# Query chunks in two parts, two gate chunks among the keys, two weight buffers in a dead set

## The chip, the cores and the metric

One Trainium2 chip, eight cores. Each core takes 64 tokens of the prompt and one sampled token (65 rows) through the whole layer; nothing passes between cores. The time is device microseconds of the slowest core. A profile shows one execution, here of core 5.

## What is computed

One decoder layer, all in float32:

```
xn = RMSNorm(x);  [q|k|v|glu|gates] = xn @ w_in
A = dilated attention(q, k, v) @ w_attn_out          # 3 groups x 8 heads x 64
C = silu(LayerNorm(dwconv31(GLU(glu)))) @ w_conv_out
h = x + (sigmoid(gA)*A + sigmoid(gC)*C) @ w_o
y = h + relu(RMSNorm(h) @ w1)^2 @ w2                 # hidden 4096
```

## The kernel before, in words

All weights come as 76 chunks of 1 MB (128 x 2048 float32), and the list ORDER says which chunk is used when: eight GLU chunks, six query chunks (Q), twelve key/value chunks (KV), eight gate chunks, then the output projections of convolution and attention, w_o, and 32 chunks of the feed-forward. The program of every engine runs over this list by hand; nothing is planned at run time.

SP issues the load of chunk c (`load`, L441) into one of five buffers w_raw, a sixth from chunk 31 on (it lies in the low part of a set of x that the last chunk using it, KV 9, leaves dead). Before the load SP waits until the chunk that held the buffer has been read. One after another from chunk 12 on, 29 copies of cache rows from memory to memory are issued behind the loads.

A GLU chunk is used as it is, as float32 weights. A chunk that is_split names is made into two parts first: ScalarE writes w_high (`split_high`, L738, three buffers), VectorE w_low = w_raw - w_high (`split_low`, L946, two buffers). TensorE then runs three products in place of one: high x high, high x low, low x high. For a KV chunk these are 48 matmuls of 258 columns, for a row chunk (gates, outputs, feed-forward) 12 of 512. In the kernel before, Q chunks too are used as float32 weights (`q_chunk`, L554).

ScalarE and VectorE go through the chunks in steps. Step e begins when TensorE has finished chunk e: first the chunk's own work (`jobs`), then ScalarE splits chunk e+3 and VectorE chunk e+2, then the rest (`later`); on ScalarE a KV step has `later` ahead of the split. So what an engine does in step e delays the part that TensorE needs two or three chunks on. In `later` of the steps in CONV_SUM_AT, VectorE makes one tile of the convolution (two products, L1156, and a sum, L1159); eight such tiles are needed.

Between the chunks TensorE has short work: k_mean and v_t (in the middle of the chunk after each KV chunk), transposes of the queries (q_t), scores, transposes of probabilities, pv and s_pv. After the last KV chunk the tail of the attention and the end of the convolution branch run beside the gates: ScalarE loads the sigmoid table and makes the gates and c_act, then c_high, VectorE c_low, for which the first CONV chunk waits.

Of the kernel before, what the change touches and what calls it, by code (L numbers as in the profile page):

```python
# [18 lines left out]
F32 = mybir.dt.float32  # L19
F32R = mybir.dt.float32r  # L20
# [5 lines left out]
P = 128  # L26
# [50 lines left out]
ORDER = [(GLU, n, 0) for n in range(5)]  # L77
ORDER += [(Q, 0, 0), (Q, 0, 1), (GLU, 5, 0), (Q, 1, 0), (GLU, 6, 0), (Q, 1, 1), (GLU, 7, 0), (Q, 2, 0), (KV, 0, 0), (Q, 2, 1)]
ORDER += [(KV, 1, 0), (GATE, 0, 0), (KV, 2, 0), (GATE, 0, 1)]
ORDER += [(KV, _j, 0) for _j in range(3, PAIRS * G)]  # L80
ORDER += [(GATE, n, half) for n in range(1, 4) for half in range(2)]
ORDER += [(CONV, 0, 0), (CONV, 0, 1), (CONV, 1, 0), (ATTN, 0, 0), (CONV, 1, 1), (ATTN, 1, 0)]
# [9 lines left out]
KV_END = KV_AT[-1]  # L92
SPLIT_INDEX = [sum(kind not in (GLU, Q) for kind, _, _ in ORDER[:c]) for c in range(CHUNKS)]

# [41 lines left out]
AMID[S_PV_AT + 2] += [("s_pv", 3)]  # L136
GATE_AT = S_SCORES_AT + 1
MERGED_T_AT = (AT[CONV, 1, 1], AT[MERGE, 0, 0])
# [19 lines left out]
COPY_AT = 12  # L158
CONV_SUM_AT = [4, 5, 6, 8, 9, 10, 12, 14]
assert len(set(CONV_SUM_AT)) == KT  # L160
# [4 lines left out]

RAW_MORE = (31,)

# [18 lines left out]
def is_split(c):  # L186
    return ORDER[c][0] not in (GLU, Q)


def build_step(nc, weights, xt, x_own, consts, norm1_gain, params, q_gain, cache_k, cache_v, state, y, k_out, v_out, u_out,  # L190
               k_copy, v_copy, state_copy):
    ctx = ExitStack()
    with ctx:
# [97 lines left out]
        RAW_END = at2  # L291
        a_tok, at2 = place("a_tok", [ROWS, D], F32, X0)
        c_tok, at2 = place("c_tok", [ROWS, D], F32, at2)
        x_sq, at2 = place("x_sq", [P, KT, XC], F32, QT0)
# [12 lines left out]
        assert at2 <= XN_END  # L307
        hid_high, at2 = place("hid_high", [P, D_FF // P, ROWS], F32R, X0)
        hid, at2 = place("hid", [ROWS, 2, HALF], F32, at2)
        hid_sq, at2 = place("hid_sq", [ROWS, 2, HALF], F32, at2)  # L310
        assert at2 <= X0 + 4 * 2 * KT * XC
        hid_low, at2 = place("hid_low", [P, D_FF // P, ROWS], F32R, RAW_END)
        assert at2 <= X_END
# [115 lines left out]
        def _(sp):  # L429
            def load(c):  # L430
                b, _, held = RAW_BUFFER[c]

                if held is not None:
                    if is_split(held):
                        sp.wait_ge(low_done, SPLIT_INDEX[held] + 1)
                    else:
                        sp.wait_ge(chunk_done, held + 1)
                elif b == RAW:

                    sp.wait_ge(chunk_done, KV_AT[(PAIRS - 1) * G] + 1)  # L440
                sp.dma_start(raw[b][:, :], weights[c]).then_inc(raw_full[b], 16)  # L441
# [40 lines left out]
        def _(pe):  # L482
# [37 lines left out]
            def kv_chunk(c, j):  # L520

                x_set = int(j % G > 0)
                s = SPLIT_INDEX[c]
                w_high, w_low = by_tile(high[s % HIGH]), by_tile(low[s % LOW])
                pe.wait_ge(high_done, s + 1)
                for tile in range(2):
# [9 lines left out]
                    if tile == 0:  # L536
# [3 lines left out]
            x_own_high, x_own_low = (x[:, 1, :, OWN_AT:OWN_AT + ROWS] for x in (x_high, x_low))  # L540
            operands = {CONV: (c_high, c_low), GATE: (x_own_high, x_own_low),
                        ATTN: (attn_high, attn_low), MERGE: (m_high, m_low), FF1: (h_high, h_low), FF2: (hid_high, hid_low)}

            def q_chunk(c, n, half):

                b, fill, _ = RAW_BUFFER[c]
                w = by_row(raw[b])
                out, k0 = acc(Q, n)[0:ROWS, :], 4 * half
                if half == 0:
                    open_acc(Q, n)  # L550
                pe.wait_ge(x_norm, 2 * KT)
                pe.wait_ge(raw_full[b], 16 * fill)
                for k in range(4):
                    mm = pe.matmul(out, xn[:, 1, k0 + k, OWN_AT:OWN_AT + ROWS], w[:, k, :], start=half == 0 and k == 0,  # L554
                                   stop=half == 1 and k == 3)
                    if k == 1:
                        amid(c)
                mm.then_inc(chunk_done, 1)

            def row_chunk(c, kind, n, half):  # L560
# [4 lines left out]

                ready, value = {CONV: (c_low_done, 1), GATE: (x_low_done, 2), ATTN: (attn_low_done, 1),
                                MERGE: (m_low_done, half + 1), FF1: (h_low_done, half + 1), FF2: (hid_low_done, n + 1)}[kind]
# [139 lines left out]
            for c, (kind, n, half) in enumerate(ORDER):  # L707
                if kind == GLU:
                    glu_chunk(c, n)
                elif kind == KV:  # L710
                    kv_chunk(c, n)
                elif kind == Q:
                    q_chunk(c, n, half)
                else:
                    row_chunk(c, kind, n, half)
                behind(c)
# [3 lines left out]
        def _(act):  # L720
# [41 lines left out]
            def jobs(e):  # L762
# [48 lines left out]
                if kind == GATE and half == 1:  # L811
# [41 lines left out]
            def later(e):  # L853
# [21 lines left out]
                if e == GATE_AT:  # L875
                    act.preload_act_table_set(SIGMOID)
                    act.wait_ge(gate_in, 2)
                    act.activation(gate_0[:, :, :], gate_0[:, :, :], ACT.Sigmoid).then_inc(gate_done, 1)
                if e == CONV_ACT_AT:
                    act.wait_ge(c_gain, 2)  # L880
                    act.activation(c_act[:, :, :], c_tiles, ACT.Sigmoid).then_inc(c_sig, 1)
                if e == CONV_ACT_AT + 1:
                    act.wait_ge(c_act_done, 1)
                    act.activation(c_high[:, :, :], c_act[:, :, :], ACT.Copy).then_inc(c_high_done, 1)
                if e == AT[CONV, 0, 0]:
# [52 lines left out]
        def _(dve):  # L938
# [34 lines left out]
            def jobs(e):  # L973
# [65 lines left out]
                if kind == ATTN:  # L1039
                    dve.wait_ge(*gate_ready(0, n))  # L1040
                    cols = slice(n * HALF, (n + 1) * HALF)
                    dve.tensor_tensor(a_tok[:, cols], acc(ATTN, n)[0:ROWS, :], gates[n][:, 0, :], ALU.mult).then_inc(a_gated, 1)
                    if n == 0:
                        merge(0)
# [50 lines left out]
            def later(e):  # L1095
# [31 lines left out]
                if e == CONV_ACT_AT:  # L1127
# [252 lines left out]
```

## Time and profile before

| | before |
|---|---|
| median of 3 runs (lowest, highest) | 338.58 us (338.08, 339.51) |
| the profiled execution | 341.51 us |
| its span on core 5, the slowest | 339.7 us |
| TensorE busy | 313.7 us, 92% |
| VectorE busy | 240.8 us, 71% |
| ScalarE busy | 190.2 us, 56% |
| moved by DMA | 92.65 MB, 273 GB/s over the span |

The page's 40 slices show where an engine or the DMA goes quiet, its waits who released whom. TensorE's busy time counts a pipelined matmul longer than it holds the engine, so here chunks are measured from the start of one to the start of the next. The chunk numbers c0 to c75 are places in ORDER.

### The profile page before, as it was taken

To read this page: it belongs to the slowest core of one execution; us is meant where nothing else is said; L and a number is where in the kernel's file an instruction comes from. 1 tells how busy PE (TensorE), PEld (TensorE's weight loads), DVE (VectorE), ACT (ScalarE), POOL (GpSimd) and SP (SyncE) were. 2 spreads that over 40 slices of the span, in tenths; PEclk is the share of its full clock that TensorE was granted. 3 is DMA by queue.
4 is the path that set the end of the run, shared out by engine and by line. 5 is a ranking of instruction groups with operands and counts; after the bars stand their busy time and mean duration, and the time that the engine had idled before them with its cause. 6 is when DMAs were issued, how large, how long until landed. Compare 5 with 4: busy or idle time off the path is not lost.

```text
span 339.7 us, 4636 instructions; the slowest of 8 cores (334.9 to 339.7 us)
## 1 busy us (share of the span) xinstructions
PE 313.7 (92%) x1787; PEld 228.9 (67%) x1787; DVE 240.8 (71%) x229; ACT 190.2 (56%) x231; POOL 20.1 (6%) x32
## 2 busy tenths in 40 slices
PE   0897999999699999999999999997899999998986
PEld 0797857767478999999987675543456655654543
DVE  1564799996995456364466569976797987777775
ACT  3224410346255456456467597555599976777751
POOL 2000030033002002002202000000000000000000
PEclk9997999999979999999999999999699999999999
DMA  5999998999999999652999999999999999999951
GB/s 120 312 312 332 331 326 283 294 277 283 270 269 289 244 252 264 180 159 84 231 269 247 228 260 276 292 314 342 334 326 341 341 300 352 334 327 342 335 208 31
DMA packets 16479, 92.65 MB, mean 273 GB/s; under 512 B 2278, under 2 KB 4647, under 8 KB 6474
## 3 DMA queue, kind: packets, MB, share of 16 engines
q1 hardware_dynamic: 14844, 89.47, 86.9%
q10 hardware_dynamic: 1102, 1.76, 2.4%
q0 software_dynamic: 512, 1.13, 1.1%
q8 instruction: 14, 0.23, 0.3%
q14 instruction: 7, 0.06, 0.1%
HBM read 91.22 MB, written 8.06 MB: 292 GB/s over the span
## 4 chain that ended last, share of the span: by engine, by line
PE 42%; DMA 25%; DVE 15%; issue 7%; ACT 7%; SPq 3%; DVEq 0%; ACTq 0%
DMA w_raw<-weights 13%; DMA w_raw_x_low<-weights 8%; PE ps L535 6%; PE ps L530 6%; PE ps L531 6%; PE ps L583 5%; DVE w_low L946 5%; DVE prod L1156 5%; PE ps L578 5%; PE ps L579 5%; DMA xn<-xt 4%; ACT w_high L738 2%; PE ps L617 2%; PE ps L697 2%; DVE c_all L1159 1%
## 5 line engine op out<-in xcount | busy, mean ns | idle before, releaser
L946 DVE TENSOR_TENSOR w_low<-w_raw,w_high 128x2048 fp32r<-128x2048 f32 x54 | 123.4, 2290 | 17.1 <-ACT w_high L738 9.5
L738 ACT ACTIVATE w_high<-w_raw 128x2048 fp32r<-128x2048 f32 x54 | 103.1, 1912 | 23.3 <-DMA w_raw<-weights 20.4
L530 PE MATMUL ps<-x_high,w_high 128*128 128x258 f32 x192 | 49.7, 296 | 0.0
L531 PE MATMUL ps<-x_low,w_high 128*128 128x258 f32 x192 | 47.3, 283 | 0.0
L530 PEld LDWEIGHTS ps<-x_high,w_high 128*128 128x128 f32 x192 | 36.4, 189 | 0.8 <-issue 0.6
L531 PEld LDWEIGHTS ps<-x_low,w_high 128*128 128x128 f32 x192 | 36.4, 189 | 0.6 <-issue 0.5
L515 PEld LDWEIGHTS ps<-xn,w_raw 128*128 128x128 f32 x224 | 32.5, 197 | 2.4 <-issue 1.6
L515 PE MATMUL ps<-xn,w_raw 128*128 128x158 f32 x224 | 33.5, 309 | 0.1
L742 ACT ACTIVATE rstd<-ps,stat 128x258 f32<-128x258 f32 x14 | 6.7, 479 | 42.5 <-PE ps L617 35.4
L578 PE MATMUL ps<-w_high,h_high 128*65 128x512 f32 x64 | 26.4, 413 | 3.1 <-DVE h_low L950 3.1
L535 PE MATMUL ps<-x_high,w_low 128*128 128x258 f32 x192 | 27.1, 284 | 0.3 <-DVE w_low L946 0.3
L579 PE MATMUL ps<-w_high,h_low 128*65 128x512 f32 x64 | 26.1, 408 | 0.0
L578 PE MATMUL ps<-w_high,hid_high 128*65 128x512 f32 x64 | 25.2, 394 | 0.0
L579 PE MATMUL ps<-w_high,hid_low 128*65 128x512 f32 x64 | 25.1, 392 | 0.0
L535 PEld LDWEIGHTS ps<-x_high,w_low 128*128 128x128 f32 x192 | 24.8, 189 | 0.5 <-DVE w_low L946 0.5
L554 PE MATMUL ps<-w_raw,xn 128*65 128x512 f32 x48 | 21.6, 592 | 0.0
L946 DVE TENSOR_TENSOR w_low<-w_raw_x_low,w_high 128x2048 fp32r<-128x2048 f32 x8 | 18.3, 2283 | 2.7 <-ACT w_high L738 2.5
L583 PE MATMUL ps<-w_low,h_high 128*65 128x512 f32 x64 | 18.3, 409 | 1.1 <-DVE w_low L946 1.1
L1156 DVE TENSOR_TENSOR prod<-u,par 128x1024 f32<-128x1024 f32 (+1 forms) x16 | 19.0, 1226 | 0.1
L738 ACT ACTIVATE w_high<-w_raw_x_low 128x2048 fp32r<-128x2048 f32 x8 | 15.4, 1920 | 6.0 <-DMA w_raw_x_low<-weights 6.0
L583 PE MATMUL ps<-w_low,hid_high 128*65 128x512 f32 x64 | 17.5, 396 | 1.1 <-DVE w_low L946 1.1
L1159 DVE TENSOR_REDUCE c_all<-prod 128x64 f32<-128x1984 f32 x8 | 17.8, 2220 | 0.3
(171 smaller groups left out, 431.6 us busy)
## 6 DMA issues: line engine op xcount, KB each, us to landing
w_raw<-weights SPq DMA_DIRECT2D x67, 1024.0 KB, 12.9
w_raw_x_low<-weights SPq DMA_DIRECT2D x8, 1024.0 KB, 13.6
xn<-xt SPq DMA_DIRECT2D x4, 516.0 KB, 10.4
k_copy<-cache_k SPq DMA_DIRECT2D x8, 256.0 KB, 10.3
v_copy<-cache_v SPq DMA_DIRECT2D x8, 256.0 KB, 13.4
k_copy<-cache_k SPq DMA_DIRECT2D x4, 255.5 KB, 9.8
v_copy<-cache_v SPq DMA_DIRECT2D x4, 255.5 KB, 12.6
w_raw<-weights SPq DMA_DIRECT2D x2, 256.0 KB, 8.5
```

The costliest lines, as they stand in the source:

```text
L515: mm = pe.matmul(acc(GLU, n, tile)[:, 0:GLU_N], w[:, k, tile, :], x, start=k == 0, stop=k == KT - 1)
L530: pe.matmul(out, w_high[:, k, tile, :], x_high[:, x_set, k, :], start=k == 0, stop=False)
L531: pe.matmul(out, w_high[:, k, tile, :], x_low[:, x_set, k, :], start=False, stop=False)
L535: mm = pe.matmul(out, w_low[:, k, tile, :], x_high[:, x_set, k, :], start=False, stop=k == KT - 1)
L554: mm = pe.matmul(out, xn[:, 1, k0 + k, OWN_AT:OWN_AT + ROWS], w[:, k, :], start=half == 0 and k == 0, stop=half == 1 and k == 3)
L578: pe.matmul(out, rows_high[:, k0 + k, :], w_high[:, k, :], start=first and k == 0, stop=False)
L579: pe.matmul(out, rows_low[:, k0 + k, :], w_high[:, k, :], start=False, stop=False)
L583: mm = pe.matmul(out, rows_high[:, k0 + k, :], w_low[:, k, :], start=False, stop=last and k == 3)
L738: act.activation(high[s % HIGH][:, :], raw[b][:, :], ACT.Copy).then_inc(high_done, 1)
L946: dve.tensor_tensor(low[s % LOW][:, :], raw[RAW_BUFFER[c][0]][:, :], high[s % HIGH][:, :].bitcast(F32), ALU.subtract).then_inc(low_done, 1)
L1156: dve.tensor_tensor(prod[:, :, t0:t0 + taps], windows(u[:, t, u0:u0 + OWN], taps), by_tap, ALU.mult).then_inc(prod_done, 1)
L1159: dve.tensor_reduce(c_tiles[:, t, 0:OWN], prod[:, :, :], AX.X, ALU.add).then_inc(conv_sum, 1)
```

## The change

The order from c5 on becomes: GLU 5, Q, GLU 6, Q, GLU 7, Q, then KV 0, Q, KV 1, Q, KV 2, Q, KV 3, gate, KV 4, gate, KV 5, KV 6, gate, KV 7, gate, KV 8 to 11, four gates, and CONV as before at c34. KV 0 moves from c13 to c11, KV 11 from c27 to c29.

Q chunks are split like the others and run through row_chunk. The convolution tiles move from steps 4, 5, 6, 8, 9, 10, 12, 14 to 5, 7, 8, 9, 10, 12, 17, 19. A seventh buffer joins; both extra ones start at c33 and c34, after KV 9. Behind the last KV chunk ScalarE's steps of table, gates and c_act run in one stretch, and c_low follows in VectorE's same step. Some tensors change their places: hid, hid_sq, c_tok; a_tok is dropped.

```diff
-ORDER += [(Q, 0, 0), (Q, 0, 1), (GLU, 5, 0), (Q, 1, 0), (GLU, 6, 0), (Q, 1, 1), (GLU, 7, 0), (Q, 2, 0), (KV, 0, 0), (Q, 2, 1)]
-ORDER += [(KV, 1, 0), (GATE, 0, 0), (KV, 2, 0), (GATE, 0, 1)]
-ORDER += [(KV, _j, 0) for _j in range(3, PAIRS * G)]
-ORDER += [(GATE, n, half) for n in range(1, 4) for half in range(2)]
+_between = [(Q, 0, 0), (Q, 0, 1), (Q, 1, 0), (Q, 1, 1), (Q, 2, 0), (Q, 2, 1), (GATE, 0, 0), (GATE, 0, 1)]
+for _n in range(5, KT):
+    ORDER += [(GLU, _n, 0)] + _between[_n - 5:_n - 4]
+for _j in range(PAIRS * G):
+    ORDER += [(KV, _j, 0)] + _between[_j + 3:_j + 4] + {6: [(GATE, 1, 0)], 7: [(GATE, 1, 1)]}.get(_j, [])
+ORDER += [(GATE, n, half) for n in range(2, 4) for half in range(2)]
...
-GATE_AT = S_SCORES_AT + 1
+GATE_AT = CONV_ACT_AT
...
-CONV_SUM_AT = [4, 5, 6, 8, 9, 10, 12, 14]
+CONV_SUM_AT = [5, 7, 8, 9, 10, 12, 17, 19]
...
-RAW_MORE = (31,)
+RAW_MORE = (33, 34)
...
 def is_split(c):
-    return ORDER[c][0] not in (GLU, Q)
+    return ORDER[c][0] != GLU
...
+        raw[RAW + 1], X_SET_END = place("w_raw_x_high", [P, CHUNK], F32, X0)
...
-                elif b == RAW:
+                elif b >= RAW:
                     sp.wait_ge(chunk_done, KV_AT[(PAIRS - 1) * G] + 1)
...
                 if e == GATE_AT:
                     act.preload_act_table_set(SIGMOID)
+                    act.wait_ge(c_gain, 2)
+                    act.activation(c_act[:, :, :], c_tiles, ACT.Sigmoid).then_inc(c_sig, 1)
+
+                    out_of_acc(gate_1[:, 0, :], (GATE, 2), ACT.Sigmoid, gate_in)
+                    act.wait_ge(c_act_done, 1)
+                    act.activation(c_high[:, :, :], c_act[:, :, :], ACT.Copy).then_inc(c_high_done, 1)
                     act.wait_ge(gate_in, 2)
                     act.activation(gate_0[:, :, :], gate_0[:, :, :], ACT.Sigmoid).then_inc(gate_done, 1)
-                if e == CONV_ACT_AT:
-                    act.wait_ge(c_gain, 2)
-                    act.activation(c_act[:, :, :], c_tiles, ACT.Sigmoid).then_inc(c_sig, 1)
-                if e == CONV_ACT_AT + 1:
-                    act.wait_ge(c_act_done, 1)
-                    act.activation(c_high[:, :, :], c_act[:, :, :], ACT.Copy).then_inc(c_high_done, 1)
```

## Rows read from the trace of the kernel before

**Rows 1.** Stretches: TensorE, its weight loads, VectorE, ScalarE, GpSimd busy (instructions), clock, DMA share, GB/s.
```profile
41.20:71.30 30.10, 30.10 (x139) 18.65 (x137) 29.76 (x26) 6.46 (x10) 2.87 (x2) 1.00 0.97 302
71.30:98.00 26.70, 22.50 (x138) 17.14 (x137) 23.86 (x27) 11.95 (x18) 5.97 (x4) 0.94 0.98 273
98.00:222.30 124.30, 123.89 (x872) 104.80 (x871) 76.15 (x89) 76.37 (x108) 9.58 (x19) 1.00 0.88 236
130.00:160.00 30.00, 29.78 (x233) 28.36 (x232) 15.92 (x23) 17.60 (x32) 3.42 (x8) 1.00 0.58 166
222.30:239.40 17.10, 12.90 (x57) 6.45 (x56) 12.07 (x11) 10.44 (x8) 0.00 (x0) 0.95 1.00 333
305.00:336.50 31.50, 29.23 (x126) 15.81 (x124) 23.93 (x14) 19.05 (x13) 0.00 (x0) 1.00 0.73 250
```

**Rows 2.** TensorE in order of time, start and us: Q, GLU and KV chunks.
```profile
60.09 3.60 PE L554 MATMUL ps<-w_raw,xn 128*65 128x512 f32 x8
63.52 4.46 PE L515 MATMUL ps<-xn,w_raw 128*128 128x158 f32 x32
67.82 3.60 PE L554 MATMUL ps<-w_raw,xn 128*65 128x512 f32 x8
...
107.14 0.28 PE L530 MATMUL ps<-x_high,w_high 128*128 128x258 f32 x1
...
112.89 0.28 PE L530 MATMUL ps<-x_high,w_high 128*128 128x258 f32 x1
```

**Rows 3.** VectorE in order of time: a convolution tile, a split, a tile beside GpSimd.
```profile
66.60 2.28 DVE L1156 TENSOR_TENSOR prod<-u,par 128x1024 f32<-128x1024 f32 x2
...
71.05 0.31 DVE L971 TENSOR_TENSOR u<-ps,glu_sig 128x158 f32<-128x158 f32 x1
71.28 2.28 DVE L946 TENSOR_TENSOR w_low<-w_raw,w_high 128x2048 fp32r<-128x2048 f32 x1
...
73.69 2.82 DVE L1156 TENSOR_TENSOR prod<-u,par 128x1024 f32<-128x1024 f32 x2
```

**Rows 4.** TensorE stalled in the query stage, and the clock of the stretch after it (columns of rows 1).
```profile
94.25 1.15 PE L617 MATMUL ps<-sq,cst 128*128 128x258 f32 x2 [3.60 <-DVE s_q L1015]
...
94.25:98.00 3.75, 3.75 (x13) 2.31 (x14) 3.66 (x6) 2.53 (x4) 0.00 (x0) 0.54 0.91 260
```

**Rows 5.** SP: its waits (us in total, times, longest), and loads of c31 and c34.
```profile
SPq L441 <- DVE w_low L946: 190.2, 54, 9.7
...
158.51 0.33 SPq L441 DMA_DIRECT2D w_raw_x_low<-weights  x1
...
172.81 0.33 SPq L441 DMA_DIRECT2D w_raw<-weights  x1
```

**Rows 6.** ScalarE ahead of CONV, and the first CONV matmul on TensorE.
```profile
168.11 2.19 ACTq L728 DMA_DIRECT2D cache_rows<-cache_v  x3
190.38 0.59 ACT L819 ACTIVATE cache_rows<-ps 3x512 f32<-3x512 f32 x1 [4.19 <-DMA cache_rows<-cache_v]
196.04 1.28 ACT L876 ACT_TABLE_LOAD   x1
...
205.23 0.45 PE L578 MATMUL ps<-w_high,c_high 128*65 128x512 f32 x1 [0.19 <-DVE c_low L950]
```

**Rows 7.** ScalarE and TensorE from w_o on; the TensorE rows begin c44, c45, c66.
```profile
236.68 1.91 ACT L738 ACTIVATE w_high<-w_raw 128x2048 fp32r<-128x2048 f32 x1 [1.49 <-DMA w_raw<-weights]
238.50 0.41 ACT L851 ACTIVATE h_high<-h_gain 128x260 fp32r<-128x260 f32 x1
239.42 0.69 PE L578 MATMUL ps<-w_high,h_high 128*65 128x512 f32 x1 [3.08 <-DVE h_low L950]
...
244.80 0.42 PE L578 MATMUL ps<-w_high,h_high 128*65 128x512 f32 x1
...
304.96 0.41 PE L578 MATMUL ps<-w_high,h_high 128*65 128x512 f32 x1
```

More of the change, by code:

```diff
@@ L92 @@
 KV_END = KV_AT[-1]
-SPLIT_INDEX = [sum(kind not in (GLU, Q) for kind, _, _ in ORDER[:c]) for c in range(CHUNKS)]
+SPLIT_INDEX = [sum(kind != GLU for kind, _, _ in ORDER[:c]) for c in range(CHUNKS)]
 ACC = {}
@@ L136 @@
 AMID[S_PV_AT + 2] += [("s_pv", 3)]
-GATE_AT = S_SCORES_AT + 1
+GATE_AT = CONV_ACT_AT
+assert GATE_AT > S_SCORES_AT and GATE_AT > AT[GATE, 2, 1] and GATE_AT < AT[GATE, 3, 1]
 MERGED_T_AT = (AT[CONV, 1, 1], AT[MERGE, 0, 0])
@@ L291, in build_step @@
         RAW_END = at2
-        a_tok, at2 = place("a_tok", [ROWS, D], F32, X0)
-        c_tok, at2 = place("c_tok", [ROWS, D], F32, at2)
+        raw[RAW + 1], X_SET_END = place("w_raw_x_high", [P, CHUNK], F32, X0)
+        c_tok, at2 = place("c_tok", [ROWS, D], F32, KT0)
+        assert at2 <= KC0
         x_sq, at2 = place("x_sq", [P, KT, XC], F32, QT0)
@@ L307, in build_step @@
         assert at2 <= XN_END
-        hid_high, at2 = place("hid_high", [P, D_FF // P, ROWS], F32R, X0)
-        hid, at2 = place("hid", [ROWS, 2, HALF], F32, at2)
-        hid_sq, at2 = place("hid_sq", [ROWS, 2, HALF], F32, at2)
+        hid_high, at2 = place("hid_high", [P, D_FF // P, ROWS], F32R, X_SET_END)
         assert at2 <= X0 + 4 * 2 * KT * XC
+        hid, at2 = place("hid", [ROWS, 2, HALF], F32, QBD0)
+        assert at2 <= QT0
+        hid_sq, at2 = place("hid_sq", [ROWS, 2, HALF], F32, QT0)
         hid_low, at2 = place("hid_low", [P, D_FF // P, ROWS], F32R, RAW_END)
@@ L524, in kv_chunk @@
                 w_high, w_low = by_tile(high[s % HIGH]), by_tile(low[s % LOW])
+                pe.wait_ge(x_low_done, 2)
                 pe.wait_ge(high_done, s + 1)
@@ L540, in _ @@
             x_own_high, x_own_low = (x[:, 1, :, OWN_AT:OWN_AT + ROWS] for x in (x_high, x_low))
-            operands = {CONV: (c_high, c_low), GATE: (x_own_high, x_own_low),
+            operands = {Q: (x_own_high, x_own_low), CONV: (c_high, c_low), GATE: (x_own_high, x_own_low),
                         ATTN: (attn_high, attn_low), MERGE: (m_high, m_low), FF1: (h_high, h_low), FF2: (hid_high, hid_low)}
[L544 to L558, printed above, removed]
             def row_chunk(c, kind, n, half):
@@ L564, in row_chunk @@
                 rows_high, rows_low = operands[kind]
-                ready, value = {CONV: (c_low_done, 1), GATE: (x_low_done, 2), ATTN: (attn_low_done, 1),
+                ready, value = {Q: (x_low_done, 2), CONV: (c_low_done, 1), GATE: (x_low_done, 2), ATTN: (attn_low_done, 1),
                                 MERGE: (m_low_done, half + 1), FF1: (h_low_done, half + 1), FF2: (hid_low_done, n + 1)}[kind]
@@ L711, in _ @@
                     kv_chunk(c, n)
-                elif kind == Q:
-                    q_chunk(c, n, half)
                 else:
@@ L810, in jobs @@
                     inverse_root(ln_rstd[:, :], aux(("c_var", 0))[:, 0:ROWS], 1.0, c_ln, c_rstd, 1)
-                if kind == GATE and half == 1:
+                if kind == GATE and half == 1 and n != 2:
                     branch, at_half = GATES[n]
@@ L1041, in jobs @@
                     cols = slice(n * HALF, (n + 1) * HALF)
-                    dve.tensor_tensor(a_tok[:, cols], acc(ATTN, n)[0:ROWS, :], gates[n][:, 0, :], ALU.mult).then_inc(a_gated, 1)
+                    dve.tensor_tensor(merged[:, cols], acc(ATTN, n)[0:ROWS, :], gates[n][:, 0, :], ALU.mult).then_inc(a_gated, 1)
                     if n == 0:
@@ L1083, in merge @@
                 cols = slice(i * HALF, (i + 1) * HALF)
-                dve.tensor_tensor(merged[:, cols], a_tok[:, cols], c_tok[:, cols], ALU.add).then_inc(merged_done[i], 1)
+                dve.tensor_tensor(merged[:, cols], merged[:, cols], c_tok[:, cols], ALU.add).then_inc(merged_done[i], 1)
             def h_part(i):
@@ L1131, in later @@
                     dve.tensor_tensor(c_act[:, :, :], c_tiles, c_act[:, :, :], ALU.mult).then_inc(c_act_done, 1)
-                if e == CONV_ACT_AT + 2:
                     dve.wait_ge(c_high_done, 1)
```

## The prediction

> **What bounds the kernel now.** I read the busy times by stretch first [rows 1]. TensorE is busy 30.1 of 30.1 us from 41.2 to 71.3 and 123.9 of 124.3 from 98 to 222.3. It is idle in three later places: 4.2 us between 71.3 and 98, 4.2 between 222.3 and 239.4, 2.3 after 305. VectorE is as full as TensorE up to 71.3 (29.76 of 30.1) and nearly so up to 98 (23.86 of 26.7). The DMA has a hole: share 0.58 from 130 to 160, 12.6 us unused, while from 222.3 it stands at 1.00. SP's waits say why: 190 us in 54 waits for w_low, that is, loads wait for buffers; c31's stood for the end of KV 9 until 158.51 [rows 5]. So there are three regimes: TensorE with VectorE close behind it until 98, TensorE alone until 222, and then late weights.
>
> The three gaps have names. At 94.25 TensorE had stood 3.60 us for VectorE's query copies, and the next 3.75 us ran at a granted 0.54, about the 1.2 GHz level: 1.7 us lost [rows 4]. At 236.68 ScalarE had waited for the load of c45; h_high stood behind that split and came at 238.50, TensorE stood 3.08, and c44 took 244.80 - 239.42 = 5.38 us; its first matmul shows 0.69 us where that of c45 shows 0.42 [rows 7]. From c45 to c66 a chunk took (304.96 - 244.80)/21 = 2.865 us, the ten after 305 took 31.5 us, 3.15 each [rows 1, 7].
>
> **The change part by part.** Prices from start to start: a float32 Q chunk 63.52 - 60.09 = 3.43 us, GLU 4.30, KV 5.75 (107.14 to 112.89) [rows 2]; a split row chunk 2.86 [rows 7]. VectorE: a convolution tile 71.05 - 66.60 = 4.45, a split 2.28, some 2.25 where another instruction follows at once [rows 3]. ScalarE: a split 1.9 [rows 7].
>
> Queries in parts. TensorE saves 6 x (3.43 - 2.86) = 3.4 us. ScalarE gets 6 x 1.9 = 11.4 us, which its idle time takes (6.46 busy of 30.1, 11.95 of 26.7 [rows 1]). VectorE gets 6 x 2.25 = 13.5 us where it has 0.3 and 2.8 us free. Two tiles leave (8.9 us), so this is the dangerous part, and I walk it, an engine's next start being the later of its own end and what it waits for. Smaller VectorE instructions are put at 0.2 to 0.6.
>
> VectorE from 46.3: tile 0 to 50.8, split c8 53.0, tile 1 57.9, query sums, split c10 60.7, tile 2 65.2, split c11 67.6, tile 3 72.1, split c12 74.5, tile 4 79.5 (beside GpSimd, 0.5 longer), split c13 81.7, k_feat and sums, split c14 85.0, tile 5 89.5, split c15 91.7. TensorE: c5 from 41.2, c6 45.5, c7 48.3, c8 52.6, c9 55.5, c10 59.8, all without a wait; c11 (KV 0) from 62.6 reaches its low part at 64.8 and stands 2.9 us for the split at 67.6; c12 0.5; c13 (KV 1) from 75.5 is at 77.7 and stands 4.1; c15 0.6. No tile lies in steps 13 to 16, so the query copies follow the query products directly and the old 3.60 us wait does not come back; q_t, k_mean, the first scores and one accumulator cost some 2.3 us in c17 to c21 (the tiles of steps 17 and 19 stand ahead of the copies and of a split). Stalls: 10.4 us against 3.6 + 0.3 before.
>
> The two long pauses bring the low clock twice. At 1.7 us each that would be 3.4, but TensorE is waiting for VectorE anyway and part of it falls into the next stall (the 0.5 of c12, 1.2 of c13's 4.1 and the 0.6 of c15); I keep 1.1 against the 1.7 of before. Sum at the start of c23: -3.4 + 10.4 - 3.9 + 1.1 - 1.7 = +2.5 us. Bounds: -9 (no stall at all: -3.4 - 3.9 - 1.7) and +9 (the worst of the rivals and a little more).
>
> The GpSimd surcharge: a pair of products beside a GpSimd product took 2.82 against 2.28, 0.54 more [rows 3]. The Trainium skill (GPSIMD Engine Reference, section 1, Specifications) says that GpSimd shares its SBUF interfaces with VectorE and contends with VectorE instructions that have two SBUF inputs. The new splits and the tiles are such instructions, so by the rule most of GpSimd's 5.97 busy us between 71.3 and 98 would fall on them, about three times what the walk holds, and by it the sum would be 1.1 us worse; the one row agrees with the rule. The walk holds 0.5 us for it.
>
> Gates among the keys. Two chunks of 2.86 us go ahead of the end of the KV stage; TensorE has no gap there, so this by itself gives nothing. It takes 5.7 us out of the stretch in which the attention's tail and the end of the convolution ran beside six gates. ScalarE now has there, from KV 11 to c_high, five splits (9.5 us), table load 1.28 [rows 6], and about 10 us of small steps, 21 us, against 22 of TensorE, and 4.19 us of that stretch it stood for cache_v, issued at 168.11 and usable at 190.38 [rows 6]. That load is issued after KV 10 still, about 8 us later, and needed the same 18 us after; I take the same wait. Then c_low comes 7.3 us after c32 ends, where TensorE is ready 5.9 us after it (probabilities, c33, pv, one s_pv): 1.4 us of stall, where 0.19 was [rows 6]. Bounds 0 and 5.6 (1.4 plus the whole 4.19 again). I take 1.4: the wait of before is the nearest row.
>
> In a sentence of its own: the Trainium skill (DMA: Bandwidth & Descriptors, section "Queues, rings and completion order") lets each DMA engine take turns between the rows that have work, by which ScalarE's three loads would hardly mind more weights in flight; 22 us for 640 KB [rows 6] does not look like an equal turn, and by the rule this stall would be 0 and the sum 1.4 us better.
>
> Two more buffers. KV 9 ended at 158.51; two gates and the lag put it at 158.5 + 5.7 + 2.5 = 166.7. There c33, c34 and c35 are issued at once, where c34 went at 172.81 [rows 5] and c35 later; c36 follows near 172. From then on a load follows the split seven chunks before, not six. TensorE is by now 3.9 us late (2.5 + 1.4), but w_o's weights are there before they are needed: by the walk c43 is issued at 214 and c45 near 221, wanted some 15 us later. So from c40 to c44 it is four chunks at 2.86 and about 1 us of transposes and h_low, 12.4 us in place of 17.1 [rows 1]: -4.7. The pause of 3.08 goes and with it the slow c44: 5.38 to 3.1, -2.3. If this cover failed (loads late again) both, 7.0 us, stay. What is late next is TensorE itself.
>
> The last stage. Ten chunks at 2.865 in place of 3.15 save up to 2.8 us; loads follow splits at nearly the old times from c46 on, so I take half, -1.4; bounds 0 and -2.8. The convolution's missing a_tok and the moved hid tensors change addresses only: nothing, since no instruction or wait is added; the added wait for x_low ahead of KV is long met.
>
> Sum: +2.5 + 1.4 - 4.7 - 2.3 - 1.4 = -4.5 us on the profiled execution: 341.5 to 337.0, its span 339.7 to 335.2. That execution stands 2.9 us above the median of the runs; the same difference from 338.58 gives 334.1.
>
> **The rivals.**
>
> VectorE stays behind (slower). Place: c8 to c17. All six tiles run at the 2.82 of [rows 3] (+3.2), and both pauses cost their full 1.7 (+2.3); TensorE reaches c23 near 143.3. The loads, which follow splits, are as late as TensorE, so the 1.4 at the end is lost as well: -4.5 + 6.9 = +2.4, 341.0. It decides from a c23 later than about 142. For it: VectorE's 29.76 of 30.1 [rows 1] with 13.5 us more. Against: ScalarE and DMA are free there and the 2.82 was seen beside GpSimd alone. Chance 0.25.
>
> The tail takes the gain (no change). ScalarE's chain ahead of CONV stands for cache_v twice as long, +2.1, and the last stage stays paced by transfers, +1.4: -1.0, 337.6. For it: c33 to c36 and their copies fill the queue just then. Against: TensorE's other work fills most of the wait. Chance 0.17.
>
> VectorE is not the bound (larger gain). If splits slip in ahead and half of the 10.4 us of stalls and their clock do not come: -4.5 - 5.2 - 0.5 = -10.2, 328.4. For it: the walk takes every wait in full. Against: the order on VectorE is fixed. Chance 0.14.
>
> The change does not do what it says: the two buffers could be loaded no earlier than before, as they still wait for KV 9. The 7.0 us of w_o then stay and the time is 341.1; since c35 too can go at KV 9 I count this within the first rival.
>
> **How the numbers follow.** Forecast 334.1 with chance 0.44, its own range 331 to 336.9; larger gain 0.14, no change 0.17, slower 0.25. A measurement of this kernel can tell 0.5%, 1.7 us, from no change: below 336.9 is faster (0.44 + 0.14 = 0.58), up to 340.3 the same (0.17), above it slower (0.25). The range for 8 in 10 reaches from 329.0 to 341.5, which leaves the far ends of the first and third rival outside.
>
> **What would show it.** In the profile after: TensorE's waits name w_low or L946 ahead of KV 0 and KV 1 for 2 to 5 us each; c23 starts between 135 and 140; the clock is low for a few us after each; the DMA's hole of 130 to 160 is filled only after about 165; CONV's first matmul waits 1 to 3 us for c_low; no wait of 3 us for h_low, and c44 takes about 3 us; feed-forward chunks at 2.87 almost to the end. The prediction is wrong if c23 starts after 142, if the wait ahead of CONV passes 5 us, or if ScalarE's splits still wait for weights in w_o.

## The result and the profile after

The changed kernel takes **342.43 us** (median of 4 runs, 341.42 to 344.56) against 338.33 of the kernel before (4 runs, 338.04 to 339.51) on the same chip: a ratio of 1.012, 95% interval 1.0093 to 1.0146. 334.1 was forecast, with a range up to 341.5. The change makes the kernel slower.

The profiled execution took 341.77 us, core 4 the slowest with 340.0. To compare eight cores with eight, the table takes the start of a chunk's first matmul, counts from the end of GLU 4 on the same core, and gives the median over the cores.

| us after the end of GLU 4 | before | after | later by | forecast |
|---|---|---|---|---|
| KV 6 starts | 87.4 | 90.2 | 2.8 | 2.5 |
| KV 11 ends (two gates more ahead of it, 5.7 us) | 135.6 | 145.1 | 9.6 | 8.2 |
| c36, second half of CONV | 170.0 | 179.9 | 9.9 | 3.9 |
| c40, w_o begins | 181.4 | 191.2 | 9.9 | 3.9 |
| c44 | 196.8 | 203.5 | 6.7 | -0.8 |
| c45 | 201.3 | 206.9 | 5.6 | -3.1 |
| end | 294.9 | 295.5 | 0.6 | -4.5 |

So both halves of the forecast can be judged: from c40 on the change gains 9.3 us (8.4 forecast), ahead of it it loses 9.9 (3.9 forecast). The two profiled executions differ by 0.3 us only (341.77 and 341.51), so the table accounts for what the forecast missed in them; the 1.2% is the difference of the medians of the runs.

TensorE's waits of the profile after, core 4 (who waits, for whom: us in total, times, longest):

```profile
PE ps L541 <- DVE w_low L934: 7.3, 2, 4.1
PE ps L568 <- DVE c_low L938: 1.9, 1, 1.9
PE ps L536 <- ACT gate L748: 1.4, 2, 1.0
...
PE ps L582 <- DVE q_tok L1092: 1.1, 2, 0.8
...
PE ps L568 <- DVE h_low L938: 0.5, 1, 0.5
```

And where they stand, in order of time on core 4 (start, us, the idle time before in brackets):

```profile
65.28 1.76 PE L541 MATMUL ps<-x_high,w_low 128*128 128x258 f32 x8 [3.26 <-DVE w_low L934]
...
80.32 2.09 PE L541 MATMUL ps<-x_high,w_low 128*128 128x258 f32 x8 [4.06 <-DVE w_low L934]
...
156.53 0.39 PE L536 MATMUL ps<-x_high,w_high 128*128 128x258 f32 x1 [0.97 <-ACT gate L748]
...
208.24 0.45 PE L568 MATMUL ps<-w_high,c_high 128*65 128x512 f32 x1 [1.86 <-DVE c_low L938]
...
216.81 0.63 PE L568 MATMUL ps<-w_high,c_high 128*65 128x512 f32 x1
217.24 0.63 PE L569 MATMUL ps<-w_high,c_low 128*65 128x512 f32 x1
...
221.11 0.40 PE L569 MATMUL ps<-w_high,c_low 128*65 128x512 f32 x1
221.35 0.39 PE L568 MATMUL ps<-w_high,c_high 128*65 128x512 f32 x1
...
244.00 0.45 PE L568 MATMUL ps<-w_high,h_high 128*65 128x512 f32 x1 [0.51 <-DVE h_low L938]
```

The first wait stands ahead of KV 0's low part, the second ahead of KV 1's, the one of 1.86 ahead of CONV; the pause of 3.08 ahead of c44 [rows 7] has become 0.51.

Ahead of CONV the cores differ. On core 3 ScalarE waits 10.14 us for the load of cache_v, where core 4 shows 2.54. TensorE then stands 4.53 us for s_prob (the sampled token's probabilities, which ScalarE makes behind that copy), and no wait for c_low is left (ScalarE, VectorE and TensorE of core 3 in order of time):

```profile
201.76 0.58 ACT L807 ACTIVATE cache_rows<-ps 3x512 f32<-3x512 f32 x1 [10.14 <-DMA cache_rows<-cache_v]
...
205.00 0.38 DVE L1126 TENSOR_SCALAR s_prob<-s_prob,stat 8x323 f32<-8x323 f32 x1
...
205.53 0.46 PE L650 MATMUL ps<-cst,s_prob 8*128 8x8 f32 x3 [4.53 <-DVE s_prob L1126]
...
211.54 0.69 PE L568 MATMUL ps<-w_high,c_high 128*65 128x512 f32 x1
```

Cores 0, 6 and 7 stand 2.01, 1.19 and 2.17 us for s_prob as well; in the kernel before no core does. What the waits leave behind is seen on core 4 at 216.81: matmuls follow each other every 0.43 us there, and every 0.24 at 221.11. The stretches behind the three waits on core 4 (TensorE, its weight loads, VectorE, ScalarE, GpSimd busy, then the granted clock, DMA share, GB/s):

```profile
65.30:70.90 5.60, 5.60 (x33) 5.59 (x34) 5.57 (x6) 0.00 (x0) 1.06 (x1) 0.70 1.01 282
82.40:87.00 4.60, 4.60 (x26) 4.60 (x25) 4.57 (x4) 0.00 (x0) 0.00 (x0) 0.59 0.99 320
208.20:222.00 13.80, 13.76 (x49) 9.40 (x50) 6.71 (x9) 6.31 (x7) 0.56 (x1) 0.63 0.97 285
```

The same work in the kernel before, core 4, in one stretch:

```profile
196.00:222.00 26.00, 26.00 (x134) 16.78 (x133) 22.68 (x20) 19.21 (x17) 0.56 (x1) 1.00 0.99 277
```

In the changed kernel a core's whole span goes with its clock: in the four runs cores at .99 took 333 to 336 us, the slowest core of each run had .965 to .970 and took 339.6 to 342.5. The time is that of the slowest of eight.

The experiments ran on four other chips, on each of which at least one die was granted a lower clock, so that the kernel before takes 344 to 357 us there; kernels are compared on one chip only, by ratio or by the spans of the die that was less slowed.

### The profile page after: what moved, and what is told of

Read it like the earlier page. It is cut to its first block, busy times and chain, and to the rows that moved or that the text cites. A ratio compares the mean times of both kernels' runs of the same rounds, so it can differ in the third digit from the quotient of the medians.

```text
span 340.0 us, 4706 instructions; the slowest of 8 cores (335.9 to 340.0 us)
## 1 busy us (share of the span) xinstructions
PE 311.3 (92%) x1811; PEld 237.1 (70%) x1811; DVE 254.2 (75%) x235; ACT 200.7 (59%) x237; POOL 23.1 (7%) x32
## 4 chain that ended last, share of the span: by engine, by line
PE 56%; ACT 4%; DVE 3%; issue 2%; ACTq 0%; DVEq 0%
PE ps L568 13%; PE ps L569 13%; PE ps L573 12%; PE ps L536 4%; PE ps L541 3%; PE ps L537 3%; PE ps L687 2%; ACT w_high L726 2%; DVE w_low L934 2%; PE ps L625 1%; PE ps L607 1%; PE ps L662 1%; PE ps L582 1%; PE ps L640 1%; PE ps L694 1%
## 5 line engine op out<-in xcount | busy, mean ns | idle before, releaser
L934 DVE TENSOR_TENSOR w_low<-w_raw,w_high 128x2048 fp32r<-128x2048 f32 x55 | 126.3, 2306 | 15.7 <-ACT w_high L726 9.2
L536 PE MATMUL ps<-x_high,w_high 128*128 128x258 f32 x192 | 50.6, 298 | 1.5 <-ACT gate L748 1.4
L537 PE MATMUL ps<-x_low,w_high 128*128 128x258 f32 x192 | 49.4, 292 | 0.0
L536 PEld LDWEIGHTS ps<-x_high,w_high 128*128 128x128 f32 x192 | 38.3, 200 | 2.8 <-ACT gate L748 1.8
L537 PEld LDWEIGHTS ps<-x_low,w_high 128*128 128x128 f32 x192 | 38.3, 199 | 0.3
L541 PE MATMUL ps<-x_high,w_low 128*128 128x258 f32 x192 | 28.8, 296 | 7.3 <-DVE w_low L934 7.3
L520 PE MATMUL ps<-xn,w_raw 128*128 128x158 f32 x224 | 31.6, 299 | 0.8 <-ACT glu_sig L762 0.8
L520 PEld LDWEIGHTS ps<-xn,w_raw 128*128 128x128 f32 x224 | 30.7, 189 | 1.8 <-issue 1.0
L568 PE MATMUL ps<-w_high,x_high 128*65 128x512 f32 x56 | 23.3, 415 | 0.0
L569 PE MATMUL ps<-w_high,x_low 128*65 128x512 f32 x56 | 22.0, 393 | 0.0
L784 ACT ACTIVATE sq<-ps 128x258 f32<-128x258 f32 x12 | 4.6, 384 | 26.6 <-PE ps L541 21.8
L1146 DVE TENSOR_REDUCE c_all<-prod 128x64 f32<-128x1984 f32 x8 | 17.8, 2220 | 0.3
## 6 DMA issues: line engine op xcount, KB each, us to landing
xn<-xt SPq DMA_DIRECT2D x4, 516.0 KB, 10.1
```

Source lines behind the costliest of these rows:

```text
L520: mm = pe.matmul(acc(GLU, n, tile)[:, 0:GLU_N], w[:, k, tile, :], x, start=k == 0, stop=k == KT - 1)
L536: pe.matmul(out, w_high[:, k, tile, :], x_high[:, x_set, k, :], start=k == 0, stop=False)
L537: pe.matmul(out, w_high[:, k, tile, :], x_low[:, x_set, k, :], start=False, stop=False)
L541: mm = pe.matmul(out, w_low[:, k, tile, :], x_high[:, x_set, k, :], start=False, stop=k == KT - 1)
L568: pe.matmul(out, rows_high[:, k0 + k, :], w_high[:, k, :], start=first and k == 0, stop=False)
L569: pe.matmul(out, rows_low[:, k0 + k, :], w_high[:, k, :], start=False, stop=False)
```

## The experiments

Theory A: the low clock behind the three new pauses is the loss. Theory B: it is the query split's own work on VectorE and ScalarE. Theory C: it is the gates and buffers, through ScalarE's chain and the loads. Theory D was formed after the first eight runs and stands where they lead to it; runs are grouped by what they ask.

**Idle matmuls in the pauses**, alone.

```diff
+ 14 and 18 matmuls of 258 columns ahead of KV 0's and KV 1's wait for w_low
+ 8 matmuls of 512 columns ahead of c34's wait for c_low
```

> The changed kernel with idle matmuls put into its three new pauses of TensorE: 14 ahead of KV 0's low part, 18 ahead of KV 1's, 8 ahead of the first convolution chunk (their product is thrown away). No other engine has less to do and nothing comes earlier, so this asks whether it is the pauses that cost, or the low clock behind them. Theory A (the low clock behind the pauses, different on each core, the time being that of the slowest core): all cores near .99 and 336 to 339 us. Theory B (the query splits' work on VectorE and ScalarE itself, which makes TensorE late): 342 to 343 us, since the lateness stays, with a clock that no longer matters. Theory C (the gates and the two buffers: ScalarE's chain and the loads behind them): 342 us.

Measured 344.79, the kernel before 344.58 beside it. The times that the theories named were meant for the first chip, where the kernel before takes 338.33: by the ratio, 1.0006, this would be 338.5 there, in theory A's range. On cores 0 to 3 the clock was .987 and the span 334.6, where the kernel before had .973 and 335.8. It was repeated beside the changed kernel:

> The changed kernel unaltered, as the control for the three runs beside it: 1.007 to 1.015 of the kernel before.

> Beside the control: the changed kernel with idle matmuls in its three new pauses (14, 18 and 8, their product is thrown away), every other engine's work and order as it is. Theory A (low clock behind the pauses): 3 to 5 us under the control, KV 6 reached 1 us earlier or not at all, the second convolution stage 2 to 4 us. Theory D: the clock is a part only, ahead of KV 6 nearly nothing as VectorE is late there anyway, behind c_low 2 to 4 us; in all 2 to 4 us under the control.

The control took 349.74 (before: 344.32), the idle matmuls 344.85, a ratio to the kernel before of 1.0006 (0.9967 to 1.0045). The stretch with CONV on core 1, first of the control, then with idle matmuls (the clock is the third number from the end):

```profile
206.00:222.00 16.00, 14.11 (x74) 9.75 (x74) 9.89 (x11) 11.40 (x12) 0.56 (x1) 0.89 0.99 302
```

```profile
206.00:222.00 16.00, 15.18 (x82) 9.95 (x81) 11.48 (x12) 12.97 (x12) 0.56 (x1) 1.00 1.00 316
```

On cores 0 to 3, KV 6 is reached 2.5 us earlier (89.1 for 91.5), c36 3.3 (175.8 for 179.1), and the end stays 3.3 earlier (295.0 for 298.3). No other engine's work came earlier by design; the clock was kept. So the low clock is a part, some 3 us on these cores, and not the whole. The time is 4.9 us under the control, as Theory A had it, but both theories had KV 6 earlier by 1 us at most. Six of the eight cores now take 31.0 us from KV 11's end to c36; the other two wait for s_prob again (0.7 and 1.4 us) and take 32.6 and 33.3.

**KV chunks with all high products first.**

```diff
-  per tile: high products; (tile 0: wait w_low); low products
+  high products of tile 0 and 1; wait w_low; low products of tile 0 and 1
```

> The changed kernel with the key/value chunks in another order: the high products of both tiles first, then the wait for w_low, then the low products of both. 3.5 us of useful work move into the waits of 3.3 and 4.1 us ahead of KV 0 and KV 1. Theory A: the pauses there are gone or under 1 us, the clock of 65 to 90 us is near 1.00, KV 6 starts some 2 us earlier, and the time is 338.5 to 340 (the pause ahead of the convolution is left). Theory B (VectorE is late anyway): KV 6 is reached no earlier, as the next chunks wait instead, 341.5 to 342.5. Theory C: 342.

Measured 352.29, 346.99 to 354.04 (before 344.58): slower, and no theory foresaw it. TensorE's waits, core 1:

```profile
PE ps L544 <- DVE w_low L935: 3.6, 2, 2.2
PE ps L536 <- ACT gate L749: 3.4, 2, 2.0
PE ps L574 <- DVE w_low L935: 2.5, 2, 2.2
...
PE ps L536 <- DVE k_feat L1099: 1.2, 1, 1.2
PE ps L536 <- ACT q_sq L749: 1.0, 1, 1.0
```

The waits of KV 0 and KV 1 fell to 3.6 in all, but the second tile's accumulator is now asked for earlier in all twelve chunks and is not yet read out (L536). This run doesn't decide between the theories.

**ScalarE's steps ahead of CONV turned round.** In the changed kernel ScalarE, core 4, does this before c_high:

```profile
202.07 1.90 ACT L726 ACTIVATE w_high<-w_raw 128x2048 fp32r<-128x2048 f32 x1
...
204.12 1.28 ACT L864 ACT_TABLE_LOAD   x1
205.42 0.64 ACT L866 ACTIVATE c_act<-c_all 128x520 f32<-128x520 f32 x1
205.96 0.57 ACT L748 ACTIVATE gate<-ps 65x512 f32<-65x512 f32 x1
206.82 0.64 ACT L870 ACTIVATE c_high<-c_act 128x520 fp32r<-128x520 f32 x1 [0.28 <-DVE c_act L1119]
```

A split of 1.90 and a table load of 1.28 stand on the path to c_low.

```diff
+ if e == GATE_AT: load the sigmoid table      # ahead of s_prob_t
- split_high(e + HIGH); later(e)
+ later(e); split_high(e + HIGH); sigmoid of gate_0   # in step GATE_AT only
```

> The changed kernel with ScalarE's steps ahead of the convolution in another order: the sigmoid table loaded two chunks earlier, c_act, gate_1 and c_high ahead of the split of the next chunk, the sigmoid of gate_0 behind it. c_low should come some 2 to 3 us earlier, so that the first convolution chunk no longer waits for it. Theory A: the clock of 206 to 222 us is 1.00, the second convolution stage begins some 3 us earlier, time 339 to 341 (the pauses ahead of KV 0 and KV 1 are left). Theory B: only the wait of 1.9 us matters and VectorE's lateness stays: 341.5 to 342.5. Theory C: the whole loss behind KV 11 comes back, 337 to 339.

Measured 343.26, before 344.58; cores 0 to 3 334.8 against 335.8. The wait for c_low is 0.07 us on five of the eight cores and 0.92 on three, c34 and c35 take 7.46 us at the median of those cores, the waits ahead of KV 0 and KV 1 (5.8 in all on core 1) stay. By the ratio, 0.996, this would be 337.0 on the first chip, at the lower end of theory C's 337 to 339 and under theory A's 339 to 341: the steps ahead of CONV are a large part of the loss.

**Query chunks float32 again**, all else as changed.

```diff
-SPLIT_INDEX = [sum(kind != GLU ...
+SPLIT_INDEX = [sum(kind not in (GLU, Q) ...      # and q_chunk back
```

> The changed kernel with its query chunks as float32 products again, unsplit as before; gates, buffers and convolution tiles stay as changed. TensorE has 3.4 us more, VectorE 13.5 and ScalarE 11.4 less. Theory A: w_low no longer keeps KV 0 and KV 1 waiting, the clock of 60 to 90 is near 1.00 apart from the old pause for the queries; 338 to 340.5, the pause ahead of the convolution being left. Theory B: the whole loss goes, 335 to 337, as the gain in w_o and behind stays. Theory C: 342 to 344.

Measured 344.03, before 344.58; cores 0 to 3 332.5 against 335.8. KV 6 comes at 85.5 after GLU 4 there. By the ratio, 0.998, the time would be 337.8 on the first chip, between theories A and B; by the spans of cores 0 to 3, 0.990, it would be 335, theory B's. This spoke for theory B, as the splits' work on VectorE, 13.5 us by the prediction's sum, was gone. The next four runs shared a chip on which the kernel before takes 357.12.

> The changed kernel itself, unaltered, as the control for the runs beside it. Theories A, B and C alike: 1.005 to 1.015 of the kernel before. Theory A adds: core by core the span goes with the granted clock, a core at .99 near 333 us and one at .965 near 341 (about 3 us for each .01), so the slowest core is the one that had the low clock longest.

360.19: 1.009 of the kernel before.

> The changed kernel with the idle matmuls ahead of KV 0's and KV 1's low parts (14 and 18, their product is thrown away) and ScalarE's steps ahead of the convolution in the other order; so all three new pauses are gone, the last by earlier c_low, not by idle work. Theory A: clock .985 or more on an undisturbed die, spans there 331 to 334, 4 to 5 us under the control's median; Theory B: at most 2 us under the control. Theory C: as A behind KV 11, but with no gain from the idle matmuls: 2 us under the control.

354.07, 6.1 us under the control; cores 0 to 3 342.6 (before 343.5, control 344.9), 2.3 under it: by the time beyond theory A, by these cores between A and B.

> The changed kernel with float32 query chunks, unsplit, and with ScalarE's steps ahead of the convolution in the other order; gates, buffers and tiles stay. If what the query split costs and what the ScalarE chain costs are separate places, their gains add up. On cores of an undisturbed die from the end of GLU 4 to the last chunk the changed kernel took 295.9, the chain alone 291.7, the float32 queries alone 289.7; added, 286 to 288 (Theory A and B). Theory C, that both only repair the same wait ahead of the convolution: 289 to 290. In time 5 us or more under the control.

354.52, cores 0 to 3 338.9: 6 us under the control. On these cores KV 6 comes 3.6 us earlier than in the control (87.2 for 90.8) and KV 11's end to c36 takes 29.4 for 31.8: the two gains stand in two places and add up, but to 6 us, where 8 to 10 were expected of theories A and B and 6 to 7 of C. The sizes behind those sums come from other chips, so this run does not decide.

> The changed kernel with the eight convolution tiles on every second chunk (5, 7, 9, ... 19) in place of 5, 7, 8, 9, 10, 12, 17 and 19, so tiles stand in 13 and 15 after all. VectorE's work up to KV 1 is 4.45 us less at chunk 8 and 10, and as much more behind. Theory A: pauses spread to several of 1 to 2 us, the clock stays low as long: within 1 us of the control. Theory B: as VectorE's sum of work is the bound up to c20, the lateness at KV 6 is the same, within 1 us. If only the two long pauses matter: 2 to 3 us under the control.

356.68, 3.5 us under the control, but only 1.3 on cores 0 to 3 (343.6); and by the trace of core 1 no wait for w_low ahead of KV 0 or KV 1 is left at all, with the query split in place: only one of 3.1 us for the query copies. Theories A and B had said within 1 us, so the time alone is no strong sign; the waits that are gone are. Theory D, from this: the split is not at fault, nor are gates and buffers; the tiles crowded into chunks 7 to 12 are, and the wait for c_low with its clock.

**Both orders mended.**

```diff
-CONV_SUM_AT = [5, 7, 8, 9, 10, 12, 17, 19]
+CONV_SUM_AT = [5, 7, 9, 11, 13, 15, 17, 19]     # and ScalarE's steps turned round
```

> The changed kernel with two orders altered: the convolution tiles on every second chunk, 5 to 19, and ScalarE's steps ahead of the convolution turned round. Query split, gates and both buffers stay. Theory D, formed from the runs before (the loss of the change is the crowding of the tiles into chunks 7 to 12, which stops TensorE ahead of KV 0 and KV 1, plus the wait for c_low with the low clock behind it; split, gates and buffers are not at fault): no wait for w_low ahead of KV 0 and KV 1, none over 1 us for c_low, and 0.975 to 0.985 of the kernel before, about the gain that the prediction had. Theory B (the query split itself costs): 0.99 to 1.00, since the split is still there.

**338.95 us, before 344.33: 0.9837 (0.9801 to 0.9873).** The query split, the gates among the keys and both buffers are all in it. Of theory C the chain of ScalarE's steps remains, as one half of the loss. Core 1's stretch of 206 to 222, which was at .68 in the changed kernel's first profile and at .89 in the control on this chip:

```profile
206.00:222.00 16.00, 16.00 (x78) 10.10 (x76) 14.30 (x14) 12.70 (x9) 0.56 (x1) 0.94 0.98 318
```

> As the run beside it (tiles on every second chunk, ScalarE's steps turned round) and the query chunks float32 and unsplit as well. Theory B: 1 per cent or more under the run beside it. Theory D: VectorE then has room, so that the split costs nothing more where the tiles are spread; the float32 chunks have 3.4 us more of TensorE, and the time is the same or up to 3 us above the run beside it.

342.09: with the tiles spread, float32 queries cost 3.1 us, so the split's own work is no loss there. Theory B falls.

> As the first of these runs, with the last two tiles two chunks and one chunk later (19 and 20 in place of 17 and 19), so that VectorE's query copies of chunk 17 no longer stand behind a tile. With the tiles on every second chunk TensorE's longest wait of that stretch was 3.1 us for those copies. Theory D: that wait falls to 1 us or less and the time is 1 to 2 us under the first run; if VectorE's sum of work up to chunk 20 is the bound, it comes back ahead of KV 4 or KV 5 and the time is the same.

343.05, ratio 0.9933 (0.9908 to 0.9957): slower than with tiles at 17 and 19. The wait for the query copies stayed at 4.7 us, which it also is in the kernel with both orders mended (core 1), and TensorE now waits 1.9 us for rstd, which follows the last tile. A miss.

> The changed kernel with the convolution tiles on every second chunk, 5 to 19, and nothing else altered, beside the control. Theory D (crowded tiles make two of the three new pauses): 2.5 to 4.5 us under the control, KV 6 reached 3 to 4 us earlier, the wait for c_low still 1.9 us. Theory B (the query split's work itself): within 1 us of the control.

347.56; control 349.74: 2.2 us under it, a little less than Theory D's least. On cores 0 to 3 the span is 334.8 (control 340.7, before 339.4) and KV 6 comes at 85.0 for 91.5. On cores 4 to 7 much of it is lost again behind c_low. The wait was 1.9 us on five of the eight cores (1.1 to 2.7 on the others); c34 and c35 then took 7.46 us on three of these five and 12.2 to 12.8 on two. A pause of one size costs 0 or 5 us of clock, by core. KV 6 came 6.5 us earlier on cores 0 to 3 and 5.5 on the others, where 3 to 4 were expected: the two waits with their clock.

**One buffer.**

```diff
-RAW_MORE = (33, 34)
+RAW_MORE = (33,)
```

> The changed kernel with one more weight buffer in place of two (that for chunk 33; the memory of the other stays empty). The change's gain behind the convolution, w_o 3.2 us shorter and the next chunk 1.1 us, is put down to the buffers. If both count (Theory D and A): ScalarE waits for weights again in w_o, the four chunks take 1 to 3 us more and the time is 1 to 3 us over the changed kernel's (1.015 to 1.02 of the kernel before). If one is enough: as the changed kernel, about 1.01.

348.73, 1.0107 (1.007 to 1.0145), against 1.012 with two. The second buffer brought no gain in time; but TensorE is late in this kernel, so it was put into the mended one:

> The changed kernel with tiles on every second chunk, ScalarE's steps turned round, and one more weight buffer in place of two. With two it took 0.984 of the kernel before, and weights then lay ready 4 to 5 us ahead of their split in w_o. If the second buffer carries the gain, as the prediction had it: ScalarE waits for weights from c40 on, w_o takes 15 us or more for four chunks and the next, the time is 0.99 to 1.00 of before. If not: w_o as with two, 13.5 us, and 0.982 to 0.988.

339.37, 0.986 of the kernel before, w_o 13.5 us as with two. ScalarE's waits for weights, first of the kernel before, then of this one, each on its slowest core:

```profile
ACT w_high L738 <- DMA w_raw<-weights: 20.4, 18, 2.3
ACT w_high L738 <- DMA w_raw_x_low<-weights: 6.0, 4, 2.4
```

```profile
ACT w_high L726 <- DMA w_raw<-weights: 3.2, 4, 1.3
ACT w_high L726 <- DMA w_raw_x_low<-weights: 2.6, 2, 2.1
```

26 us of waits have become 6 with no more memory than before. By the landings (medians of eight cores, after the end of GLU 4) c36 is in at 150.3 in place of 157.2, c40 at 170.6 in place of 177.8. Two chunks more, the moved gates, are loaded before the load that waits for KV 9; at 3 to 4 us a chunk that is these 7 us. That the gates carry it is read from the landings; a kernel with the gates back in place was not tried.

**The kernel before once more, and the mended one.**

> The kernel before, unaltered, for a second profile of it. If the late weights of w_o belong to the kernel (the prediction's view): w_o again takes 15 to 17 us for four chunks, and c44 over 4 us. If they belonged to that one execution: w_o takes 13.5 us or less, c44 3.4, and the prediction counted a gain of up to 7.0 us that other executions cannot give. KV 6 is reached 87.4 us after the end of GLU 4 in either case.

> The changed kernel with the tiles on every second chunk and ScalarE's steps turned round, run again: 0.98 to 0.987 of the kernel before, as in its first run; KV 6 reached 1 us earlier than in the kernel before beside it, c36 at about the same time, w_o shorter by what the second profile of the kernel before leaves to gain.

352.47 and 346.64, where the kernel before had 352.04: 0.985, and on cores 4 to 7 329.9 against 338.0. By the second profile w_o takes 13.4 and 13.5 us on two of the cores 4 to 7 and 15.0 and 15.8 on the other two, so neither expectation holds for all. My number for KV 6 was a miss: this execution of the kernel before reached it at 90.5 on cores 4 to 7, for the clock between 60 and 90 us was .83 to .92 on cores 4 to 6, where the first profile shows 1.00 up to 71.3 [rows 1]. Yet its last matmul ended 294.5 us after GLU 4, within half a us of the first profile: the splits of c42, c43 and c44 began within 0.07 us of their weights' landing, and three us of TensorE's lateness disappeared into that wait. Of c44's price, three of these four cores show 3.4 us and one 4.6. In the mended kernel beside it KV 6 comes at 85.2 on these cores and c36 at 169.3 for 173.1, where about the same was expected.

## Why the prediction was wrong

**The walk of the query stage held, but for its clock.** Waits of 2.9 and 4.1 us were forecast for KV 0 and KV 1; 3.26 and 4.06 stand there on core 4. KV 6 is 2.8 us late, 2.5 forecast; c23 began at 135.5 to 137.9 on the eight cores, between 135 and 140. The clock term in it was too small: 1.1 us, where idle matmuls brought back 2.5 on cores 0 to 3 (and 1.6 on 4 to 7). What the walk did not ask is whether the order that it walked was the reason: with tiles on every second chunk KV 6 comes 5.5 to 6.5 us sooner than in the control.

**The step that failed is the term of 1.4 us for the tail ahead of CONV**, with its bounds of 0 and 5.6. Without a stall (mended kernel) KV 11's end to c36 takes 21.7 + 7.4 = 29.2 us; in the changed kernel's eight cores it takes 32.4 to 37.9, median 35.1. So the term is 6.0 us at the median and 8.7 at the worst core. In the control on another chip it is smaller, 31.0 to 35.7, median 32.5. Two parts of the step were wrong.

The first is the wait for cache_v. "I take the same wait" rested on the 4.19 us of core 5 [rows 6], the longest in the kernel before, where the eight cores have 0.0 to 4.2, median 0.7. In the changed kernel ScalarE waits 1.2 to 10.1 us for that load, median 6.2. On the three cores where it waits less than 4.2 (2, 4 and 5) TensorE stands 1.86 us for c_low, near the forecast 1.4. On the five others it stands 2.7 to 4.5 us, on four of them (0, 3, 6, 7) partly or wholly in the second wait, for s_prob. The median over the cores is 2.9 us. What delays the load is not shown. The second buffer does not settle it: with one the wait was 3.0 us at most in the changed kernel (control 3.2 to 5.5), but up to 7.5 in the mended one (5.2 with two).

The second is the clock. A low clock was priced in the query stage, from [rows 4], and not here, where the kernel before had a pause of 0.19 [rows 6] and a clock of 1.00. What the waits leave of the lost time is 1.5 to 4.8 us by core, median 2.9, and every core has a low clock there: on cores 0, 3 and 7 already behind the wait for s_prob (0.50 from 205.5 to 211.5 on core 3, the 1.2 GHz level), on the others behind that for c_low. With idle matmuls in the pause the six cores without a wait for s_prob take 31.0 us, 1.8 over the 29.2: that is the pause alone. The bound of 5.6 was made of waits alone.

**A wait of 1.0 us more was not seen.** KV 6 to the end of KV 11 takes 54.9 for 48.1, two gates being 5.7: the KV chunks behind the gates ask for an accumulator that ScalarE has yet to read (L536, 0.97). The sentence that gates among the keys give nothing by themselves missed this, and perhaps missed the other way too: by the landings it is their move that brings the weights 7 us earlier.

**The gain from w_o on came, by another cause.** c40 to c44 takes 12.24 us, 12.4 forecast, c44 3.4 for 3.1, the last ten chunks 28.2 for 31.5 (3.3 gained, 1.4 forecast, 2.8 its bound). But it was put down to the second buffer, and one does as well.

**The start of the sum was one core's.** 17.1 and 5.38 us [rows 1, 7] are those of core 5, the worst of that execution in both; the eight cores have 14.9 to 17.1 and 3.4 to 5.4, medians 15.4 and 4.5. That execution stood 2.9 us over the median of the runs; how much of it is due to these two, no run shows. I carried the 2.9 over to the changed kernel, whose own profile stands 0.7 under its median. The miss of 8.3 us is then 4.8 in the profiled executions (337.0 forecast, 341.8), 2.9 and 0.7. The 4.8 answer to 5.1 in the medians: 6.0 before c40, less 0.9 gained more behind it. Of the 6.0, the tail ahead of CONV is 4.6, the accumulators 1.0, KV 6 0.3.

**The rivals.** The one that ended on the slow side had another place and condition: VectorE behind up to c17, c23 near 143. That did not happen. "The tail takes the gain" (chance 0.17) had the right place, a longer wait for cache_v, but at 2.1 us, without the clock, and with a last stage that gains nothing, where 3.3 us were gained. Nor did any of the three signs named as proof against: c23 after 142, over 5 us ahead of CONV, weights late in w_o. All three looked at the length of a wait or a place; none at what follows a short one.

**GpSimd's share.** GpSimd worked from 69.84 for 2.83 us and from 76.86 for 1.26. A pair of products beside it took 2.82 again, and then a split 3.27 (VectorE in order of time, core 4):

```profile
69.81 2.28 DVE L934 TENSOR_TENSOR w_low<-w_raw,w_high 128x2048 fp32r<-128x2048 f32 x1
72.01 2.82 DVE L1143 TENSOR_TENSOR prod<-u,par 128x1024 f32<-128x1024 f32 x2
...
77.00 3.27 DVE L934 TENSOR_TENSOR w_low<-w_raw,w_high 128x2048 fp32r<-128x2048 f32 x1
```

That is 0.54 + 0.99 = 1.5 us where the walk held 0.5; the split at 77.00 is the one that KV 1 waited for. The rule of the Trainium skill (GPSIMD Engine Reference, section 1, Specifications), by which VectorE instructions with two SBUF inputs contend with GpSimd, gave 1.1 more than the walk and came nearer; but the split at 69.81, which lay beside GpSimd's first 2.3 us, took 2.28 and lost nothing.

**The load of cache_v.** On the slowest cores of the two profiles the wait for it is 4.19 [rows 6] and 2.54 us, but over the eight cores its median rose from 0.7 to 6.2. By the Trainium skill (DMA: Bandwidth & Descriptors, "Queues, rings and completion order") each DMA engine takes turns between the rows that have work, from which the prediction made a stall of 0. The trace does not agree with that: from issue to use the three loads took 17.8 to 26.7 us by core, 18.1 to 22.3 before. Nor would a punctual load alone have removed the stall: with one buffer three cores had no wait for cache_v and still stood 1.86 us for c_low, since ScalarE's split and table load are on the path.

## What to carry to other kernels

Price a new pause of TensorE with the clock behind it, and on every core: the same 1.9 us cost nothing on one core and 5 on the next, and the slowest of eight sets the time, so a change that adds short pauses to a busy engine loses more than their sum. Where a walk shows an engine standing for another's work, try the order of that work before the work itself: here spreading four tiles, and moving one split and a table load, turned 1.2% slower into 1.6% faster. Take a wait's length and a stall's price from all cores and from more than one execution: the 4.19 us that the forecast kept were one core's, the eight had 0.0 to 4.2 before and 1.2 to 10.1 after. And lateness that loads swallow in one run is not there to gain in the next.

## What the runs showed of the hardware

TensorE's granted clock is not only lowered behind pauses. On one chip the kernel before was granted .81 from 245 to 305 us on core 1, with TensorE busy for 60.00 of the 60 us and 1.00 on cores 4 to 7 in the same execution:

```profile
245.00:305.00 60.00, 60.00 (x251) 35.83 (x250) 46.62 (x29) 45.41 (x42) 0.00 (x0) 0.81 1.00 341
```

From c45 to c66 such cores took 68.1 us, the others 60 to 62. There the change has less to gain, since weights are hardly late: w_o takes 13.71 us on cores 0 to 3 in the kernel before and in the mended one alike.
